# A fused hybrid layer on eight cores: first stage in blocks between the first units, conv blocks one unit later, Horner's rule in the triangular inverse

## What was changed

Four things change. The first stage is cut into blocks of four tiles: block 0 is done ahead of the units, blocks 1 to 3 and their rates stand between the steps of units 0 to 2, in the order that the planned times FIRST and RATES give. The reciprocal square root of the first norm moves from ScalarE (Ln, Exp) to GpSimd (pow), and x is held in four buffers and not six. The conv block of unit m stands one unit later (CS = 1), the last one after all 32 units at its own distance LAST; the first conv weights are loaded later. The two products with ones in each unit's norm become one, of a sum that GpSimd makes. The inverse's sum, before `(I + Q4)(I + Q2) W`, is now Horner's rule in Q2, three times `W0 + Q2 W`, so that Q2 and Q4 need not both be formed: 7 steps of four products and not 8, two copies on ScalarE fewer, one sum on VectorE more. All planned times are new, T is 21.969 where it was 21.92. Some tiles share memory in another way. The core of the diff, with the streams of SyncE, GpSimd, TensorE, ScalarE and VectorE in that order:

```diff
-NXT = 6
+CS = 1
+NXT = 4
-INV = {"Q": 45.43, "QT": 46.9, "Q2": 52.31, "QU": 52.99, "Q2T": 55.44, "Q2W": 58.37, "Q4T": 59.63, "Q4W": 61.49}
+INV = {"Q": 45.884, "QT": 47.242, "Q2T": 55.573, "QU": 50.693, "W1": 57.221, "W2": 59.164, "W3": 61.721}
+FIRST = (-6.237, 14.768, 27.039)
+RATES = (6.968, 30.954, 53.423)
...
+def block_at(m, i):
+
+    return T * (m + CS) + (BLOCK[i] if m < NU - 1 else LAST * i)
+
+
+def first_at(b, i):
+
+    return FIRST[b - 1] + FT * i if b else FT * (i - 4) - 4.0
+
+
+def rates_at(b):
+
+    return RATES[b - 1] if b else -1.0 - R_ROWS
...
+            def tiles(b):
+
+                for i in range(4):
+                    yield first_at(b - 1, i) + F_SCALE + 0.5
+                    sp.wait_ge(hb_ok, 4 * b - 4 + i + 1)
...
+            def rates(b):
+
+                yield rates_at(b) + R_ROWS
+                sp.wait_ge(gt_ok, b + 1)
...
+            def root(t):
+
+                pool.wait_ge(sq1_ok, t + 1)
+                own.up(pool.tensor_scalar(out=st1[:, t, 1:2], in0=st1[:, t, 0:1], scalar1=1.0 / D, scalar2=EPS, op0=ALU.mult,
+                                          op1=ALU.add))
+                own.wait(pool)
+                pool.tensor_tensor(out=st1[:, t, 3:4], in0=st1[:, t, 1:2], in1=mhalf[:], op=ALU.pow).then_inc(rs1_ok, 1)
...
+            def first_groups():
+
+                for i in range(4):
+                    yield T * (CS - 1) + 4.0 * i - 3.0
+                    load_group(0, (1, 2, 0, 3)[i])
+
+            def sums(n):
+
+                yield T * n + NORM_AT + N_SUM
+                pool.wait_ge(q2_ok, n + 1)
+                pool.wait_ge(o2_ok, n + 1)
+                pool.tensor_tensor(out=o2[:], in0=o2[:].bitcast(F32), in1=q2[:].bitcast(F32), op=ALU.add).then_inc(sum_ok, 1)
...
+            def tiles(b):
+
+                for i in range(4):
+                    yield first_at(b, i) + F_TURN
...
+            def rates(b):
+
+                yield rates_at(b)
+                pe.wait_ge(hTa_ok, 4 * b + 4)
+                pe.wait_ge(hTd_ok, 4 * b + 4)
+                if b:
+                    pe.wait_ge(bg_ok, b)
+                for i in range(4):
+                    if i:
+                        yield rates_at(b) + STEP * i
+                    for c in range(8):
+                        m = pe.matmul(PB[7][:, i * 16:(i + 1) * 16], lhsT=hT[:, c, tok(4 * b + i)], rhs=wsm[:, c, :],
+                                      start=(c == 0), stop=(c == 7))
+                m.then_inc(bg_mm, 1)
+                yield rates_at(b) + R_SUM
+                pe.wait_ge(g3_ok, b + 1)
+                if b:
+                    pe.wait_ge(gc_ok, 2 * b)
+                pe.matmul(PB[7][:, 64:96], lhsT=ltri, rhs=g3, start=True, stop=True)
+                pe.matmul(PB[7][:, 96:128], lhsT=ones, rhs=g3, start=True, stop=True).then_inc(gc_mm, 1)
+                yield rates_at(b) + R_TURN
+                pe.wait_ge(gc_ok, 2 * b + 2)
+                if b:
+                    pe.wait_ge(gt_ok, b)
+                pe.transpose(out=PB[7][0:32, 128:256], in_=gc[:, b, :, :].rearrange("p h t -> p (h t)"), identity=ident[:]).then_inc(gt_mm, 1)
...
-                yield T * n + INV["Q2"]
-                wait_read(pe, ("Q", n))
+                yield T * n + INV["QU"]
                 wait_read(pe, ("QT", n))
-                yield from four("Q2", INV["Q2"], Q1T, Q1)
-                yield T * n + INV["QU"]
                 pe.wait_ge(uv_ok, 2 * n + 2)
                 yield from four("QU", INV["QU"], Q1T, u)
                 yield T * n + INV["Q2T"]
+                wait_read(pe, ("Q", n))
                 yield from four("Q2T", INV["Q2T"], Q1, Q1T)
-                yield T * n + INV["Q2W"]
+                yield T * n + INV["W1"]
                 wait_read(pe, ("QU", n))
                 wait_read(pe, ("Q2T", n))
-                yield from four("Q2W", INV["Q2W"], Q2T, w)
-                yield T * n + INV["Q4T"]
-                wait_read(pe, ("Q2", n))
-                yield from four("Q4T", INV["Q4T"], Q2, Q2T)
-                yield T * n + INV["Q4W"]
-                wait_read(pe, ("Q2W", n))
-                wait_read(pe, ("Q4T", n))
-                yield from four("Q4W", INV["Q4W"], Q4T, w)
+                yield from four("W1", INV["W1"], Q2T, W0)
+                for name, ahead in (("W2", "W1"), ("W3", "W2")):
+                    yield T * n + INV[name]
+                    wait_read(pe, (ahead, n))
+                    yield from four(name, INV[name], Q2T, Wa)
                 yield T * n + KEYS_AT
-                wait_read(pe, ("Q4W", n))
+                wait_read(pe, ("W3", n))
                 yield from four("WK", KEYS_AT, Kc[n % 3], w)
...
-                pe.wait_ge(q2_ok, n + 1)
-                pe.matmul(bank(key)[:, :], lhsT=onesr[:], rhs=q2[:], start=True, stop=False)
-                pe.wait_ge(o2_ok, n + 1)
-                filled(key, pe.matmul(bank(key)[:, :], lhsT=onesr[:], rhs=o2[:], start=False, stop=True))
+                pe.wait_ge(sum_ok, n + 1)
+                filled(key, pe.matmul(bank(key)[:, :], lhsT=onesr[:], rhs=o2[:], start=True, stop=True))
...
-                        yield T * m + BLOCK[i4] + STEP * ch
+                        yield block_at(m, i4) + STEP * ch
...
+            def rates(b):
+
+                yield rates_at(b) + R_COPY
+                act.wait_ge(bg_mm, b + 1)
+                if b:
+                    act.wait_ge(dt_ok, b)
+                act.copy(out=bg.rearrange("p t n -> p (t n)"), in_=PB[7][:, 0:64]).then_inc(bg_ok, 1)
+                yield rates_at(b) + R_SOFT
+                act.wait_ge(bg_ok, b + 1)
+                own.up(act.activation(out=tmpa, in_=bg[:, :, 0:8].rearrange("p t h -> p h t"), func=AF.Exp, scale=-1.0))
+                act.wait_ge(dt_ok, b + 1)
+                own.up(act.activation(out=tmpb, in_=tmpb, func=AF.Exp))
+                own.wait(act)
+                act.activation(out=tmpb, in_=tmpb, func=AF.Ln, bias=1.0).then_inc(sp_ok, 1)
+                own.up(act.activation(out=tmpa, in_=tmpa, func=AF.Ln, bias=1.0))
+                own.wait(act)
+                act.activation(out=beta[:, b, :, :], in_=tmpa, func=AF.Exp, scale=-1.0).then_inc(beta_ok, 1)
+                yield rates_at(b) + R_EXP
+                act.wait_ge(gc_mm, b + 1)
+                act.copy(out=gc[:, b, :, :].rearrange("p h t -> p (h t)"), in_=PB[7][:, 64:96]).then_inc(gc_ok, 1)
...
-                w = W[n % 2][:].rearrange("p t n -> p (t n)")
-                for name in ("QU", "Q2W", "Q4W"):
+                w, w0, wa = (t[:].rearrange("p t n -> p (t n)") for t in (W[n % 2], W0, Wa))
+                yield T * n + INV["QU"] + I_SUM
+                wait_full(dve, ("QU", n))
+                if n:
+                    wait_read(dve, ("W3", n - 1))
+                taken(("QU", n), dve.tensor_tensor(out=w0, in0=UV[:, 0, :, :].rearrange("p t n -> p (t n)").bitcast(F32),
+                                                   in1=bank(("QU", n))[:, :], op=ALU.subtract))
+                for name, ahead, out in (("W1", "QU", wa), ("W2", "W1", wa), ("W3", "W2", w)):
                     yield T * n + INV[name] + I_SUM
+                    wait_read(dve, (ahead, n))
+                    if name == "W1" and n:
+                        wait_full(dve, ("W3", n - 1))
+                    if name == "W3" and n >= 2:
+                        wait_chain_full(dve, n - 2, 3, 0)
                     wait_full(dve, (name, n))
-                    if name == "QU":
-                        taken((name, n), dve.tensor_tensor(out=w, in0=UV[:, 0, :, :].rearrange("p t n -> p (t n)").bitcast(F32),
-                                                           in1=bank((name, n))[:, :], op=ALU.subtract))
-                    else:
-                        wait_read(dve, ("QU" if name == "Q2W" else "Q2W", n))
-                        taken((name, n), dve.tensor_tensor(out=w, in0=w.bitcast(F32), in1=bank((name, n))[:, :], op=ALU.add))
+                    taken((name, n), dve.tensor_tensor(out=out, in0=w0.bitcast(F32), in1=bank((name, n))[:, :], op=ALU.add))
```

More of the change, by code:

```diff
@@ L45 @@
-Y_AT, KY_AT, QS_AT, S_AT, WV_AT = 1.27, 2.3, 2.66, 2.64, -0.98
-TAIL, ZERO, U_SPLIT = 4.49, 2.49, -0.16
-STORE = 0.54
+CS = 1
+NXT = 4
+T = 21.969
+PROJ = {"k": -0.693, "q": 1.555, "v": 7.121}
+CONV = {"k": 5.248, "q": 5.344, "v": 16.269}
+Z_AT = 12.517
+BLOCK = (3.568, 10.956, 14.4, 18.441)
+STEP, TAP = 0.258, 0.521
+TURN_K, GRAM, TURN_V = 10.331, 11.523, 29.97
+WINDOW, DECAY = 25.0, 25.098
+SUB = 0.759
+SOLVE, BACK, DECAYED, SPREAD = 21.517, 22.469, 47.197, 41.749
+WEIGHTS = 1.763
+INV = {"Q": 45.884, "QT": 47.242, "Q2T": 55.573, "QU": 50.693, "W1": 57.221, "W2": 59.164, "W3": 61.721}
@@ L49 @@
+N_SUM = -6.871
+LAST = 4.013
+F_EXP, F_ROWS = 2.802, 7.311
 OUT = NU * T + 14.0
-OUT_T = 6.16
+OUT_T = 5.649
 def play(*streams):
@@ L265, in build_nc @@
     mc = [sb(f"mc{i}", [128, 512], BF16) for i in range(2)]
```

(116 more changed lines are left out.)

239 lines of the change are left out of this document (118 added, 121 removed).

## What the kernel has to compute

```python
h = rmsnorm(x, norm_in_w)
proj = h @ w_in                       # q, k, v, z of 8 heads; b, a; four groups for the short conv
qkv = silu(causal_depthwise_conv(qkv, conv_qkv_w))
q, k = l2norm(q) * 128 ** -0.5, l2norm(k)
beta = sigmoid(b_g)
g = -exp(A_log) * softplus(a_g + dt_bias)
o = gated_delta_rule_chunked(q, k, v, g, beta)   # solves (I + A) [u w] = rhs in each chunk, then a scan over chunks
o = rmsnorm(o, gdn_norm_w) * silu(z_g)
y_c = gate_b * (causal_depthwise_conv(gate_c * h_c, conv_w) + conv_b) * silu(z_c)
return rmsnorm(x + concat([o, y_c]) @ w_out, final_norm_w)
```

## Baseline

| | before |
|---|---|
| median of three runs | 999.4 us |
| the profiled execution: time / span of its slowest core | 995.07 / 993.5 us |
| granted TensorE clock of the cores, as a share of full speed | 0.978 to 0.989 |
| TensorE matmul busy | 896.1 us (90%), x5445 |
| VectorE busy | 638.4 us (64%) |
| ScalarE busy | 556.6 us (56%) |
| GpSimd busy | 504.6 us (51%) |
| hT turned in (matmuls of identb with hb) x128 | 16.2 us busy, 50.2 us idle before them |
| span 0 to 60 us: TensorE busy | 0.86 + 3.23 + 8.49 us |

### Its profile

How to read it: one execution, slowest core, us unless ns; L and a number is a source line. 1 busy time by engine, 2 the same in 40 slices (tenths; PEclk the granted TensorE clock), 3 DMA queues, 4 the chain that set the end, 5 groups by cost and what they waited for, 6 DMA issues and landing times.

```text
span 993.5 us, 18456 instructions; the slowest of 8 cores (976.9 to 993.5 us)
## 1 busy us (share of the span) xinstructions
PE 896.1 (90%) x5445; PEld 611.4 (62%) x5445; DVE 638.4 (64%) x1478; ACT 556.6 (56%) x1088; POOL 504.6 (51%) x1370
## 2 busy tenths in 40 slices
PE   0269999999999989999899999998999999599996
PEld 0145566677667757776677667766776777365442
DVE  1464667777767767777777777775777777154433
ACT  3456456666656656666566666665666666243221
POOL 2203657666756665567666765775567555300000
PEclk9999999999999989999999999998999999699999
DMA  9721155124411641144124612461144112756763
GB/s 199 196 69 47 34 69 90 39 44 90 80 29 50 85 68 39 40 90 83 29 54 82 121 44 47 76 122 38 41 84 88 40 40 45 182 183 186 227 226 135
DMA packets 114369, 87.72 MB, mean 88 GB/s; under 512 B 73280, under 2 KB 90464, under 8 KB 114272
## 3 DMA queue, kind: packets, MB, share of 16 engines
q1 hardware_dynamic: 101904, 65.53, 25.3%
q0 software_dynamic: 12368, 21.01, 14.1%
HBM read 80.19 MB, written 27.33 MB: 108 GB/s over the span
## 4 chain that ended last, share of the span: by engine, by line
PE 60%; POOL 12%; DMA 9%; DVE 7%; issue 5%; SPq 3%; ACT 3%; DVEq 0%; POOLq 0%; ACTq 0%
PE p_pb L180 59%; POOL s_UVb L171 4%; POOL s_tw L171 3%; DMA s_ml<-scr_mix 3%; DMA s_Xb<-scr_x 2%; SPq L464 2%; DVE s_acc L168 1%; DVE s_Xf L174 1%; DMA s_xt<-x 1%; ACT s_junk L156 1%; POOL s_dgq L168 1%; DMA scr_uv<-s_UVb 1%; DMA scr_mix<-s_mo 1%; POOL s_mc L171 1%; POOL s_dgk L168 1%
## 5 line engine op out<-in xcount | busy, mean ns | idle before, releaser
L180 PE MATMUL p_pb<-s_hT,s_wc 128*128 128x512 bf16 x1024 | 324.1, 390 | 0.7 <-DVE s_acc L171 0.7
L180 PE MATMUL p_pb<-s_hT,s_wh 128*128 128x512 bf16 x1024 | 310.3, 392 | 0.0
L171 POOL TENSOR_TENSOR s_tw<-s_Xb,s_UVb 32x15 f32<-32x15 f32 (+7 forms) x480 | 137.2, 286 | 118.4 <-DMA s_Xb<-scr_x 84.2
L171 POOL TENSOR_TENSOR s_UVb<-s_UVb,s_tw 32x15 f32<-32x15 f32 (+7 forms) x480 | 149.0, 310 | 37.6
L180 PEld LDWEIGHTS p_pb<-s_hT,s_wh 128*128 128x128 bf16 x1024 | 91.5, 99 | 80.2 <-issue 15.6
L180 PEld LDWEIGHTS p_pb<-s_hT,s_wc 128*128 128x128 bf16 x1024 | 90.1, 98 | 69.6 <-issue 1.7
L180 PE MATMUL p_pb<-s_wo,s_ml 128*128 128x512 bf16 x512 | 121.2, 385 | 11.3 <-DMA s_ml<-scr_mix 11.3
L171 DVE TENSOR_TENSOR s_Vs<-p_pb,s_sk 128x512 fp32r<-128x512 f32 x32 | 22.1, 692 | 144.8 <-PE p_pb L180 144.8
L156 ACT ACT_TABLE_LOAD x67 | 86.0, 1283 | 2.3 <-PEq L190 1.1
L180 PEld LDWEIGHTS p_pb<-s_wo,s_ml 128*128 128x128 bf16 x512 | 46.6, 99 | 64.8 <-issue 14.8
L162 ACT ACTIVATE s_yv<-p_pb,s_pk 128x128 fp32r<-128x128 f32 x128 | 47.8, 373 | 62.7 <-PE p_pb L180 62.6
(11 more groups left out here) (141 smaller groups left out, 2272.9 us busy)
## 6 DMA issues: line engine op xcount, KB each, us to landing
s_xt<-x SPq DMA_DIRECT2D x16, 512.0 KB, 11.4
s_wh<-wsg POOLq DMA_DIRECT2D x32, 256.0 KB, 4.5
s_wc<-wsg POOLq DMA_DIRECT2D x32, 256.0 KB, 7.3
s_Grow<-scr_g SPq DMA_DIRECT2D x32, 256.0 KB, 3.5
scr_x<-s_Xf SPq DMA_DIRECT2D x32, 256.0 KB, 2.5
s_xr<-x SPq DMA_DIRECT2D x16, 512.0 KB, 5.4
s_ml<-scr_mix SPq DMA_DIRECT2D x16, 512.0 KB, 6.7
y<-s_yt SPq DMA_DIRECT2D x16, 512.0 KB, 3.2
```

The lines of the kernel that those rows point to most:

```text
L171: return self.issued(self.engine.tensor_tensor(**operands))
L180: return self.issued(self.engine.matmul(out, **operands))
```

## Expected

The prediction took TensorE to bound the units, and loading and turning x to bound what precedes them. Its terms, -37 + 14 + 4 - 17 + 2 = -34 us, gave 965 us, 8 in 10 between 948 and 985.

## Measured

Change in run time: +5.7%.

The change made the kernel slower: the ratio to before is 1.057, 95% interval 1.049 to 1.066.

A forecast was written before the change was run, and what follows sets the result against it.

The forecast's parts named there:

- The units: In the 32 units: four 128-column products and one product with ones less save 0.55 us a unit, 17 us over 31 distances.
- The start: Ahead of unit 0: opens near 35 us, not 72, about 37 us less; 14 of products and 4 of waits given back.
- the other side: First units wait for rates and x, Horner chain for VectorE over 1 us a unit; near 1008 us; slower given 0.04.
- GpSimd's sum stays off the path: In each unit's norm: the sum GpSimd makes for the single product with ones delays nothing; no cost counted.
- The end: After unit 31: the last conv block, 32 products or 6.9 us, falls into time spent waiting for mix; 2 us more.

## Afterwards

### Why the prediction was wrong

The forecast was 965 us, a gain of 34; measured was a loss of 5.7%, 57 us. Its sum had four terms. The kernel is parted below by the copy of z, which ScalarE makes once in each of the 32 units; the spans of the parts are medians of the eight cores.

**The units (17 us less).** This is the step that failed most. The forecast took a product of 512 columns for 0.21 us and four of 128 columns for 0.3 us, hence 0.55 us a unit. It priced what TensorE no longer has to do and took for granted that TensorE would go on being what sets the pace. It did not. From the fourth unit on two units stand 25.98 us apart where it was 24.40 us, which costs 44 us over 28 distances where 15 us less had been forecast. On the slowest core TensorE stood idle 60.6 us longer over the whole kernel, and its waits for UV rose from 4.9 to 60.7 us. (UV is what VectorE makes of the result of GpSimd's solve, after this has gone through DRAM.) TensorE's busy time stayed at 896 us although it had fewer products, since the granted clock fell from 0.982 to 0.946.

**The main cause that the runs show** is the new order of the queues, not the arithmetic. With only SyncE's queue put back, so that the store of the conv mix no longer stands between the store of Xf and that of the solve's result, and the decay row is loaded early again, the kernel took 1024.4 us instead of 1055. With the decay row's load alone put back it took 1052.1 us, so the place of that one store of 128 KB a unit is worth 28 us. It stands there because the conv blocks run a unit later and their planned times were newly chosen. It stands ahead of a trip of 64 KB through DRAM that TensorE waits for. From the end of the solve to the landing of its result it takes 8.4 us in the mean of twenty middle units, 7.2 us with the store moved away and 7.1 us before; in the kernel before, VectorE and TensorE left its result lying for another 1.4 and 1.6 us, in the changed one for 0.2 and 0.3 us. With GpSimd's product of the conv mix also moved behind the solve the kernel took 1011.6 us. These two account for 43 of the 57 us.

**The start (37 us less, and 18 given back inside the first units: 14 of products and 4 of waits).** This failed too. The first z copy came 28 us earlier, at 57.7 and not at 85.4 us, and the fourth only 1.4 us earlier, at 146.7 and not at 148.1 us: the first units gave back 26 us, all that the start had brought. The first z copy gained 28 us and not 37. The products were sized about right, TensorE was busy 10.4 us longer there. The waits were not: 16.3 us beside 1.1 us, where 4 us had been forecast, 11 us of them for hb, the normalised x tile, with the granted clock of the slowest core at 0.67 from 60 to 80 us and 0.91 from 80 to 100 us.

**What the prediction named as the other side** was TensorE waiting for rates and x in the first units, and for VectorE in the three-step Horner chain, over 1 us a unit. The first half came true, as just said. The second did not: the profile of the slowest core has no wait of TensorE for VectorE's sums of that chain, where the old form of the inverse had 11.5 us of waits for W. What the forecast did not name is the wait for UV, which lies ahead of the Horner steps.

**GpSimd's sum stays off the path.** That held as far as the runs show. GpSimd waits 174.9 us for its input, which looks bad on the page; but with the sum taken out and both products with ones on TensorE the kernel took 1071.3 us, 16 us more, and GpSimd waited longer for VectorE's acc instead.

**The end (2 us more).** Measured 10 us more, 164.6 beside 154.9 us from the last z copy. The last conv block adds its 32 products, which at 0.21 us are 6.7 us (the forecast had 6.9), and it was to fall into idle time. That idle time did not shrink: TensorE waits 16.9 us in the end where it waited 11.9 us, 9 us of them for UV in the last unit (before 0.5 us) and 8 us for the first mix tiles (before 9 us). Two stretches of the slowest core there:

```profile
890.00:910.00 20.00, 10.86 (x61) 7.99 (x60) 10.09 (x18) 6.58 (x13) 5.36 (x5) 0.81 0.73 133
910.00:930.00 20.00, 12.65 (x60) 7.73 (x61) 5.96 (x11) 5.48 (x11) 11.08 (x33) 0.76 0.39 112
```

(columns: us, busy us of TensorE, its weight loads, VectorE, ScalarE and GpSimd, then clock, DMA share, GB/s). The low clock is not new there: in the kernel before, the 20 us up to 870 us have TensorE busy for 11.9 us at 0.62.

**Where the rest of the 57 us lies.** With SyncE's order and the conv mix's product both put back (1011.6 us), the distance of two units from the fourth on is 24.56 us, 4 us over before in all; the fourth z copy stands at 144.6 us, 3.5 us under before; the end takes 165.8 us, 11 us over before (190 us on two of the cores). So the 14 us that this kernel has over before lie mainly in the end, where the wait for UV in the last unit is 10.8 us.

**Not settled:** why the 17 us of fewer products do not show in the units even then. In that kernel TensorE still waits 35.9 us for UV, mostly where a head's weights change, while the kernel before with the conv mix's product moved ahead of the solve reaches 23.40 us a unit with more products in each. That the weight loads lengthen the trip is argued from the times of the waits, not shown. The Horner chain and the first stage were not undone by themselves, nor were the other planned times.

### What to carry to other kernels

When an engine is 96% busy, as TensorE was, a saving on it counts only if every other queue still delivers in time: list the trips through DRAM inside a unit and look at what is issued between their two halves before new planned times are taken over. Here one store of 128 KB a unit, in the same queue ahead of a small trip that TensorE waits for, cost 28 us over 32 units. Work moved out of an idle start into busy units is no gain by itself: here the 28 us that the start brought were given back within three units. The size of a wait on the page says little about its price: a wait of 174.9 us cost nothing, and taking away one of 117.9 us made the kernel 11 us slower.

### What the runs showed of the hardware

**Idle time of TensorE comes with a lower clock.** In stretches of 100 to 200 us between 200 and 800 us, the granted clock is 1.00 where TensorE is 99.4 to 99.6% busy (the kernel before with the conv mix's product moved), 0.97 to 1.00 where it is 95 to 98% busy (the kernel before), and 0.93 to 0.98 where it is 85 to 93% busy (the changed kernel). It is no fixed relation: from 800 to 900 us the changed kernel is 88 to 91% busy at 1.00. Between 60 and 80 us, right after waits for the rates and x, it was 0.67, much of the time at the lower of the two levels, 1.2 GHz. The Trainium skill, page "TensorE: Matmul & The Clock Gate", section "What's actually happening", says that activity releases the throttle; the traces agree in the direction, with these numbers. The clock column reads 1.00 ahead of the first change on record, which is at 38.9 us in the changed kernel: a product of 512 columns took 631 ns at 36 to 38 us, and 379 ns from 39.1 us on.

**GpSimd lengthens VectorE's instructions.** td, a VectorE instruction of 128x128 with two inputs from SBUF, takes 354 ns in the median before. In the changed kernel it takes 340 to 350 ns with nothing on GpSimd beside it, 1355 ns in the median of the 54 that overlap one of GpSimd's 128x512 products, and at most 1866 ns. VectorE and GpSimd in the changed kernel (start us, us, operation):

```profile
402.24 3.31 DVE L204 SCALAR_TENSOR_TENSOR s_td<-s_Grow,s_gc,s_mneg 128x128 f32<-128x128 f32 x4
```
```profile
401.94 1.51 POOL L201 TENSOR_TENSOR s_mc<-s_acc,s_szc 128x512 bf16<-128x512 f32 x1 [5.42 <-DVE s_acc L201]
403.42 1.30 POOL L201 TENSOR_TENSOR s_Xoff<-s_Xf,s_offm 128x512 fp32r<-128x512 f32 x1
```

The four took 3.31 us beside mc and Xoff: 1354 and 1347 ns for the first two, each of which ends 0.14 us after the GpSimd instruction that it overlaps, then 478 and 364 ns. With mc moved behind the solve the median fell from 476 to 368 ns. The Trainium skill, page "SBUF — State Buffer", section "SBUF: two separate sides", says that a VectorE instruction with two SBUF inputs and a GpSimd instruction that reads SBUF exclude each other for a whole instruction. The trace agrees in these ends. It also shows that one VectorE instruction can be passed over by several in a row: the td of 1866 ns, from 557.60 us, ends 0.16 us after an mc that itself began 0.43 us later than td; and with SyncE's order alone put back, one td stands for 3634 ns while GpSimd ends three small instructions, mc and Xoff, and ends 0.15 us after Xoff.
